# A transformer block with 32 routed experts on eight cores: the last pair's outputs combined expert by expert, and the end of the kernel by column halves

## The edit

Before, the units under experts 2p+2 and 2p+3 were those of the pair (2p, 2p+1), and the 16 of the last pair (30, 31) stood at the end. Now the pair (28, 29) is combined in 12 units under expert 30; under expert 31 come its last 4 units, which take expert 30 along (three experts in one sum), and 12 units of expert 30 alone; the end has 16 units of expert 31 alone, all of column half 0 first. The down weights lie in two buffers by column halves, so that the first half of `down` waits for one buffer only. For expert 31 the second half of `down` stands between the units 7 and 8 of the end. There the units take three pairs of PSUM banks in turn; every third unit is copied out by ScalarE to `tmpY` and added by GpSimd, the others by VectorE from PSUM. The stores are 16 of a tile's column half, in the order of the units.

```diff
--- before.py
+++ after.py
@@ -166,6 +166,7 @@
         Sg = cv(T2 + 2 * KB, 2 * KB, BF16).rearrange("p (j s) -> p j s", j=8)
         AT = [cv(T2 + 4 * KB + i * KB, KB, BF16).rearrange("p (f s) -> p f s", f=4) for i in range(2)]
         Aa = [cv(T2 + 6 * KB + i * KB, KB, BF16) for i in range(2)]
+        tmpY = [cv(T2 + 8 * KB + i * 4 * KB, 4 * KB) for i in range(2)]
         XeT = [cv(T2 + 8 * KB + i * 4 * KB, 4 * KB, BF16).rearrange("p (c s) -> p c s", c=16) for i in range(2)]
         assert T2 + 16 * KB <= 207 * KB
 
@@ -283,6 +284,8 @@
         s_Y1 = sem("moe_Y1")
         s_cm = sem("moe_comb_mm")
         s_acc = sem("moe_acc")
+        s_cpy = sem("moe_last_copy")
+        s_accp = sem("moe_acc_pool")
         s_out = sem("out_store")
 
 
@@ -338,17 +341,40 @@
 
 
 
-        def slices(ex):
+        def units_of(ex):
 
             if ex < 2:
                 return []
+            p = ex // 2 - 1
+            if ex == NEXP - 2:
+                return [((2 * p, 2 * p + 1), j, hf) for j in range(6) for hf in range(2)]
+            if ex == NEXP - 1:
+                return [((2 * p, 2 * p + 1, ex - 1), j, hf) for j in range(6, 8) for hf in range(2)] + [((ex - 1,), j, hf) for j in range(6) for hf in range(2)]
             if ex == NEXP:
-                return [(NEXP // 2 - 1, j) for j in range(8)]
-            return [(ex // 2 - 1, (ex % 2) * 4 + j) for j in range(4)]
-
-        def slice_end(ex, hf):
-
-            return 8 * (ex - 1) + hf - 1
+                return [((ex - 1,), j, hf) for hf in range(2) for j in range(8)]
+            return [((2 * p, 2 * p + 1), (ex % 2) * 4 + j, hf) for j in range(4) for hf in range(2)]
+
+        def unit_base(ex):
+
+            return sum(len(units_of(x)) for x in range(ex))
+
+        def units_end(ex, hf):
+
+            return unit_base(ex + 1) + hf - 1
+
+        LAST = unit_base(NEXP)
+
+        def by_pool(n):
+
+            return n % 3 == 2
+
+        def n_pool(n):
+
+            return sum(by_pool(x) for x in range(n))
+
+        def n_dve(n):
+
+            return LAST + n - n_pool(n)
 
         def pool_program(e):
             done = 0
@@ -404,6 +430,13 @@
                     else:
                         for q in range(2):
                             e.dma_start(out=dst[:, q * 2048:(q + 1) * 2048], in_=wx_d[ex, j][:, q * 2048:(q + 1) * 2048]).then_inc(w8sem(ex, j), 16)
+            for n, (xs_, j, hf) in enumerate(units_of(NEXP)):
+                if by_pool(n):
+                    k = n_pool(n)
+                    e.wait_ge(s_acc, LAST)
+                    e.wait_ge(s_cpy, k + 1)
+                    e.tensor_tensor(out=x1[:, j, hf * 1024:(hf + 1) * 1024], in0=x1[:, j, hf * 1024:(hf + 1) * 1024], in1=tmpY[k % 2], op=ALU.add).then_inc(s_accp, 1)
+
         def sync_program(e):
             for i in range(16):
                 if i >= 5:
@@ -427,10 +460,13 @@
             e.dma_start(out=wr3, in_=wr_d.rearrange("p (k n) -> p k n", k=16)).then_inc(s_p9c, 16)
             e.dma_start(out=brB, in_=brB_d).then_inc(s_p9c, 16)
             e.dma_start(out=g2T, in_=g2T_d).then_inc(s_p9c, 16)
-            for i in range(8):
-                e.wait_ge(s_acc, 16 * 15 + 2 * (i + 1))
-                e.dma_start(out=out_d[i * 128:(i + 1) * 128, :], in_=x1[:, i, :]).then_inc(s_out, 16)
-            e.wait_ge(s_out, 128)
+            for n, (xs_, i, hf) in enumerate(units_of(NEXP)):
+                if by_pool(n):
+                    e.wait_ge(s_accp, n_pool(n) + 1)
+                else:
+                    e.wait_ge(s_acc, n_dve(n) + 1)
+                e.dma_start(out=out_d[i * 128:(i + 1) * 128, hf * 1024:(hf + 1) * 1024], in_=x1[:, i, hf * 1024:(hf + 1) * 1024]).then_inc(s_out, 16)
+            e.wait_ge(s_out, 256)
 
         def tensor_program(e):
             e.wait_ge(s_cdve, 1)
@@ -731,7 +767,7 @@
                 elif ex == 2:
                     e.wait_ge(s_Y0 if hf == 0 else s_Y1, 1)
                 else:
-                    e.wait_ge(s_acc, slice_end(ex - 1, hf))
+                    e.wait_ge(s_acc, units_end(ex - 1, hf))
 
             def gather(ex, hf):
                 psG = psf(2 * hf, 2)
@@ -746,7 +782,7 @@
                 t.then_inc(s_ga, 1)
 
             def gateup(ex):
-                units = [(pair, j, hf) for pair, j in slices(ex) for hf in range(2)]
+                units, done = units_of(ex), 0
                 e.wait_ge(s_Xe, 2 * ex + 2)
                 for j in range(4):
                     w3 = w8buf(ex, j).rearrange("p (k n) -> p k n", k=8)
@@ -764,8 +800,10 @@
                         t = e.matmul(ps[:, bank, :], XeT[ex % 2][:, c_, :], w3[:, k, :], start=(c_ == 0), stop=(c_ == 15))
                         if k == 7:
                             t.then_inc(s_gu, 1)
-                        if k % 4 == 3 and units:
-                            combine(ex, *units.pop(0))
+                        if k % 4 == 3:
+                            while done < len(units) * (2 * j + k // 4 + 1) // 8:
+                                combine(ex, done, 2 * units[done][2], *units[done])
+                                done += 1
 
             def a_tr(ex):
                 e.wait_ge(s_Aa, ex + 1)
@@ -776,35 +814,30 @@
                     t = e.transpose(psA[:, fc, :], Aa[ex % 2][:, fc * 128:(fc + 1) * 128], ident_bf)
                 t.then_inc(s_atr, 1)
 
-            def down(ex):
-                wl3 = slot8[w8slot(4)].rearrange("p (k n) -> p k n", k=2)
-                wh3 = slot8[w8slot(5)].rearrange("p (k n) -> p k n", k=2)
-                e.wait_ge(s_AT, ex + 1)
-                e.wait_ge(s_w8[w8slot(4)], w8_count(ex, 4))
-                e.wait_ge(s_w8[w8slot(5)], w8_count(ex, 5))
-                for hf in range(2):
-                    if ex + 1 < NEXP:
-                        e.wait_ge(s_Xe, 2 * (ex + 1) + hf + 1)
-                    else:
-                        e.wait_ge(s_acc, slice_end(ex, hf))
-                    for fc in range(4):
-                        wsrc = wl3 if fc < 2 else wh3
-                        for nn in range(2):
-                            n = hf * 2 + nn
-                            t = e.matmul(ps[:, 2 * hf + nn, :], AT[ex % 2][:, fc, :], wsrc[:, fc % 2, n * 512:(n + 1) * 512], start=(fc == 0), stop=(fc == 3))
-                    t.then_inc(s_dn, 1)
-
-            def combine(ex, pair, j, hf):
-                if j % 4 == 0:
+            def down(ex, hf):
+                w3 = slot8[w8slot(4 + hf)].rearrange("p (k n) -> p k n", k=4)
+                if hf == 0:
+                    e.wait_ge(s_AT, ex + 1)
+                e.wait_ge(s_w8[w8slot(4 + hf)], w8_count(ex, 4 + hf))
+                if ex + 1 < NEXP:
+                    e.wait_ge(s_Xe, 2 * (ex + 1) + hf + 1)
+                else:
+                    e.wait_ge(s_acc, units_end(ex, hf))
+                for fc in range(4):
+                    for nn in range(2):
+                        t = e.matmul(ps[:, 2 * hf + nn, :], AT[ex % 2][:, fc, :], w3[:, fc, nn * 512:(nn + 1) * 512], start=(fc == 0), stop=(fc == 3))
+                t.then_inc(s_dn, 1)
+
+            def combine(ex, n, bank, experts, j, hf):
+                if n < 2 or (ex == NEXP and j == 0):
                     e.wait_ge(s_Y0 if hf == 0 else s_Y1, ex)
-                k = 16 * pair + 2 * j + hf
-                if k >= 2:
+                k = unit_base(ex) + n
+                if ex < NEXP and k >= 2:
                     e.wait_ge(s_acc, k - 1)
                 for nn in range(2):
-                    n = hf * 2 + nn
-                    for q in range(2):
-                        x = 2 * pair + q
-                        t = e.matmul(ps[:, 2 * hf + nn, :], SgT[x % 8][:, j, :], Yb[x % 4][:, n * 512:(n + 1) * 512], start=(q == 0), stop=(q == 1))
+                    c0 = hf * 1024 + nn * 512
+                    for x in experts:
+                        t = e.matmul(ps[:, bank + nn, :], SgT[x % 8][:, j, :], Yb[x % 4][:, c0:c0 + 512], start=(x == experts[0]), stop=(x == experts[-1]))
                 t.then_inc(s_cm, 1)
 
             sgt_tr(0)
@@ -818,10 +851,24 @@
                 a_tr(ex)
                 if ex + 1 < NEXP:
                     gather(ex + 1, 1)
-                down(ex)
-            for pair, j in slices(NEXP):
-                for hf in range(2):
-                    combine(NEXP, pair, j, hf)
+                down(ex, 0)
+                if ex + 1 < NEXP:
+                    down(ex, 1)
+            last = units_of(NEXP)
+            for n in range(16):
+                if n == 8:
+                    down(NEXP - 1, 1)
+                if n == 0:
+                    e.wait_ge(s_Aa, NEXP)
+                elif n == 1:
+                    e.wait_ge(s_SgT, NEXP)
+                elif n == 2:
+                    e.wait_ge(s_Y0, NEXP)
+                elif by_pool(n):
+                    e.wait_ge(s_cpy, n_pool(n))
+                else:
+                    e.wait_ge(s_acc, n_dve(n - 3) + 1)
```

(41 more changed lines are left out.)

## What the kernel has to compute

```python
def reference(x, ...):                      # x [4, 2048, 2048] float32
    h = rms_norm(x, norm1_g)
    z = h @ w_in                            # u, v, q, k, va, forget logits, two gates
    y_sgu = chunked_sgu(u, v, ...) @ w_proj_sgu
    y_fox = forgetting_attention(q, k, va, f_logit, ...) @ w_proj_fox
    x = x + (g_sgu * y_sgu + g_fox * y_fox) @ w_out
    h2 = rms_norm(x, norm2_g)
    return x + hierarchical_moe(h2, ...)

def hierarchical_moe(h, w_rg, b_rg, w_re, b_re, w_g, w_u, w_d):   # 32 experts in 4 groups
    # each token: its best group, and in it the two best of 8 experts (grp, top_i, w_top)
    ...
    def expert_block(args):                 # 128 routed tokens of one expert
        xi, e = args
        return (jax.nn.silu(xi @ w_g[e]) * (xi @ w_u[e])) @ w_d[e]   # 2048 -> 512 -> 2048
    ...
    y = jnp.zeros((T + 1, D), jnp.float32).at[buf_tok].add(yb * buf_gate[:, None])[:T]
    return y
```

## Where the time went without the edit

| | |
|---|---|
| Measured time, median of 3 runs | 2139.06 us (2138.48 to 2139.82) |
| The profiled execution | 2136.12 us, span of its slowest core 2134.6 us |
| Spans of the 8 cores | 2115.0 to 2134.6 us |
| Busy: TensorE matmul / VectorE / ScalarE / GpSimd | 89% / 42% / 21% / 12% of the span |
| Chain that ended last | TensorE 53%, DMA 35%, VectorE 4%, issue 4% |
| TensorE L807 (combine) | 1024 matmuls, 275.2 us busy |
| VectorE L1224 (add) | 256 adds of 128x1024, 312.1 us busy, mean 1221 ns |
| TensorE L764 (gate, up) | idle before it 93.2 us, of which weights by DMA 91.3 us |
| TensorE L794 (down) | idle before it 19.0 us, of which weights by DMA 17.8 us |
| Stores of the output | 8 of 1024 KB, median 5.3 us from issue to landing |

### One profiled run, no edit

How to read it: one execution, slowest core, us unless ns; L and a number is a source line. 1 busy time by engine, 2 the same in 40 slices (tenths; PEclk the granted TensorE clock), 3 DMA queues, 4 the chain that set the end, 5 groups by cost and what they waited for, 6 DMA issues and landing times.

```text
span 2134.6 us, 33126 instructions; the slowest of 8 cores (2115.0 to 2134.6 us)
## 1 busy us (share of the span) xinstructions
PE 1906.4 (89%) x13084; PEld 1052.8 (49%) x13084; DVE 887.8 (42%) x1364; ACT 456.1 (21%) x702; POOL 260.3 (12%) x496
## 2 busy tenths in 40 slices
PE   3899899889999999999995888888888989888886
PEld 2444454565444444444475555445545555545552
DVE  4711021121271220222244455555565656665555
ACT  4642004784332111010131111011111111101110
POOL 0001001000111001100100211111111111111110
PEclk9999899999999999999986999999999999999999
DMA  9999969999999999989997999999999999999997
GB/s 269 205 111 127 126 102 119 135 122 115 153 111 153 139 138 137 133 177 202 133 123 121 172 202 200 207 212 198 214 217 209 216 214 214 216 218 223 210 217 235
DMA packets 70373, 370.64 MB, mean 174 GB/s; under 512 B 9456, under 2 KB 9584, under 8 KB 54512
## 3 DMA queue, kind: packets, MB, share of 16 engines
q0 software_dynamic: 63600, 330.37, 92.4%
q1 hardware_dynamic: 6624, 38.16, 5.3%
HBM read 615.99 MB, written 82.84 MB: 327 GB/s over the span
## 4 chain that ended last, share of the span: by engine, by line
PE 53%; DMA 35%; DVE 4%; issue 4%; ACT 1%; POOL 1%; DVEq 0%; SPq 0%; ACTq 0%; POOLq 0%
DMA arena<-wx 34%; PE ps L642 10%; PE ps L672 6%; PE ps L488 5%; PE ps L657 5%; PE ps L764 4%; PE ps L469 4%; PE ps L807 3%; PE ps L586 3%; PE ps L523 3%; PE ps L558 2%; DMA arena<-xp 2%; PE ps L540 2%; PE ps L694 2%; PE ps L745 1%
## 5 line engine op out<-in xcount | busy, mean ns | idle before, releaser
L1224 DVE TENSOR_TENSOR arena<-arena,ps 128x1024 f32<-128x1024 f32 x256 | 312.1, 1221 | 186.6 <-PE ps L807 185.0
L764 PE MATMUL ps<-arena 128*128 128x512 bf16 x1024 | 273.4, 393 | 93.2 <-DMA arena<-wx 91.3
L807 PE MATMUL ps<-arena 128*128 128x512 bf16 x1024 | 275.2, 393 | 4.0 <-DVE arena L1224 2.5
L745 PE MATMUL ps<-arena 128*128 128x128 bf16 x4096 | 241.0, 220 | 1.9 <-issue 1.9
L745 PEld LDWEIGHTS ps<-arena 128*128 128x128 bf16 x4096 | 232.8, 98 | 2.5 <-issue 2.3
L642 PE MATMUL ps<-arena 128*128 128x512 bf16 x1024 | 224.4, 382 | 0.4 <-ACT arena L905 0.4
L764 PEld LDWEIGHTS ps<-arena 128*128 128x128 bf16 x1024 | 98.7, 100 | 236.0 <-issue 136.9
L406 POOL DMA_DIRECT2D arena<-wx x242 | 128.7, 541 | 689.7 <-PE ps L794 377.0
L807 PEld LDWEIGHTS ps<-arena 128*128 128x128 bf16 x1024 | 102.1, 101 | 137.8 <-issue 28.1
L642 PEld LDWEIGHTS ps<-arena 128*128 128x128 bf16 x1024 | 100.5, 98 | 123.0 <-issue 4.3
L1220 DVE CAST arena<-ps 128x1024 bf16<-128x1024 f32 x64 | 78.4, 1225 | 161.2 <-PE ps L745 161.2
(11 more groups left out here) (175 smaller groups left out, 1900.6 us busy)
## 6 DMA issues: line engine op xcount, KB each, us to landing
arena<-wx POOLq DMA_DIRECT2D x242, 512.0 KB, 22.0
wb<-wx POOLq DMA_DIRECT2D x71, 1024.0 KB, 29.0
arena<-wb POOLq DMA_DIRECT2D x71, 1024.0 KB, 25.3
arena<-wd POOLq DMA_DIRECT2D x104, 512.0 KB, 17.8
arena<-xo SPq DMA_DIRECT2D x16, 1024.0 KB, 12.6
arena<-xp SPq DMA_DIRECT2D x8, 1024.0 KB, 19.3
out<-arena SPq DMA_DIRECT2D x8, 1024.0 KB, 5.3
arena<-g1B SPq DMA_DIRECT2D x1, 1024.0 KB, 10.6
```

Source lines behind the costliest of these rows:

```text
L745: t = e.matmul(psG[:, cc * 128:(cc + 1) * 128], h2[:, j, c_ * 128:(c_ + 1) * 128], Sm[:, j, :], start=(j == 0), stop=(j == 7))
L764: t = e.matmul(ps[:, bank, :], XeT[ex % 2][:, c_, :], w3[:, k, :], start=(c_ == 0), stop=(c_ == 15))
L807: t = e.matmul(ps[:, 2 * hf + nn, :], SgT[x % 8][:, j, :], Yb[x % 4][:, n * 512:(n + 1) * 512], start=(q == 0), stop=(q == 1))
L1224: e.tensor_tensor(out=x1[:, j, hf * 1024:(hf + 1) * 1024], in0=x1[:, j, hf * 1024:(hf + 1) * 1024], in1=psf(2 * hf, 2), op=ALU.add).then_i ...
```

## Expected

TensorE, VectorE and stores filling the DMA engines were taken to limit the last two experts in turn. 2139 + 10 (later product) - 2 (tail) = 2147, less 1 for down waits: 2146 us, range 2138 to 2151.

## Timing with the edit

Run time went up by 0.51%.

The changed kernel takes 2151.01 us, the median of 15 runs, where the kernel before took 2140.83 us in 15 runs beside it. The ratio is 1.0051 with an interval of 1.0036 to 1.0066: about 10.9 us slower. (Runs in which one die was held at a lower clock stand in the medians but are left out of every ratio, so the 10.9 us is not the difference of the medians.)

The account below looks back on a forecast made before the run.

Parts of the forecast that it names:

- the moved adds weren't hidden: Under experts 30 and 31: TensorE waits only 0.57 us for a weight, then VectorE adds; the product starts about 10 us later.
- that term: Adds ahead of expert 31's product: +3.5 us under expert 30, +6.3 under expert 31, about 10 us together.
- the end gives back 1 to 2 us: After expert 31's product: earlier first store and smaller last store shorten the tail by 1 to 2 us.
- The gap of 1 to 2 us: In the tail: second down half, its ScalarE copy and first GpSimd add leave the in-order stores a 1 to 2 us hole.
- The 21 us: Stores at the end: 8.39 MB at about 400 GB/s take 21 us, however fast the adds are.
- the 1 us taken off for the down waits: At the waits of the down matmuls: small gains, 1 us off the total.
- the larger term: Adds put in front of expert 31's product: the product starts about 10 us later.
- The strongest other way: Expert 30's extra work hides in waits, half stores run at 426 GB/s: tail gives back 8 to 10 us, 2135 us; faster 0.10.
- the down weights by halves gain about nothing: Down weight loads: halves free about nothing earlier, since the loads run the DMA engines full there.

## Review

### Why the prediction was right in its direction and short in its size

**Main cause.** The adds moved out of the end were put in front of the last expert's SiLU product, which everything after it waits for. With the old end put back (units tile by tile, whole rows stored) and the moved adds kept, the kernel is 7.3 us slower than before (ratio 1.0034, 1.0016 to 1.0051), two thirds of the loss of 10.9 us. The rest is the stores by column halves: put alone into the kernel before they cost 3.7 us (1.0017, 1.0008 to 1.0026). Written to contiguous blocks instead, which puts the values in other places and so is no fix as it stands, the changed kernel is 3.9 us less slow, a difference whose intervals overlap but that the traces bear out: from the start of that product to the end of the span it takes 34.45 us instead of 38.5 in the mean of the eight cores. With both taken out the ratio is 0.9997 (0.9986 to 1.0007).

**That the moved adds weren't hidden: right, and shown.** The forecast said that TensorE has next to no waiting left under expert 30 and that VectorE would become the limit under expert 31. In the trace after, VectorE adds for 16.25 us without a break under expert 31, and TensorE waits 0.54 us for it before a unit's matmuls, where each add had waited for TensorE before. In six of the eight cores the products of experts 30 and 31 now stand 31.97 us apart, the same to the hundredth, where they stood 25.8 to 28.5 us apart before. It doesn't matter that VectorE is busy only 42% of the span: in that stretch it has no time left.

**The size of that term: too large, 10 us forecast, 7.3 us in time and 7.7 us (3.1 + 4.6) in the traces.** Under expert 31 the forecast was +6.3 us; from its first gate matmul to its product the slowest core takes 22.05 us instead of 16.80, +5.25 us, and the eight cores show +4.6 in the mean from product to product. One add was put at 1.25 us, from 15 adds in 18.71 us of the end before; but each of those had waited for its matmuls, and the new stretch has adds that wait for nothing: fourteen take 16.25 us, 1.16 us each. Under expert 30 the forecast was +3.5 us; the eight cores show +3.1 in the mean from the product of expert 29 to that of 30.

**That the end gives back 1 to 2 us: wrong, the step that failed.** The forecast took the start of the stores from the rows, and that came out: the first store leaves 9.3 us after the product in the mean, against 9.5 forecast and 12.5 before. The gap of 1 to 2 us that it gave the stores behind the first GpSimd add is of the right kind: the DMA share of core 2 is 0.73 in the first full 5 us of its stores, 1.35 us missing. It then took 21 us for the stores, 8.39 MB at about 400 GB/s, whatever their shape and whatever the neighbouring core does. They took 29.2 us from first issue to end instead of 24.05 before, at 222 to 267 GB/s in the slowest core while its neighbour stored too. So the end became 2.0 us longer, where it was to become 1 to 2 us shorter. The 21 us were too few for any shape: with contiguous stores the same stretch takes 25.3 us, since two cores storing at once then move 337 to 406 GB/s each. By its own terms, 9.5 + 21 + 1 to 2 us, the end would have been about 3 to 4 us shorter than the 35.3 us of the slowest core before, and only 1 to 2 were put down. With contiguous stores product to end is 34.45 us, 2.1 us shorter than before, so it is the shape of the stores that turned this term's sign. The forecast had seen that DMA was the limit there, and still changed the DMA's pattern at no price.

**The errors partly cancel, and the total is near by luck.** The adds came out 2.7 us under their term, the end about 4 us over it, the 1 us taken off for the down waits isn't seen, and the kernel before took 2140.83 us and not 2139: 2146 - 2.7 + 4 + 1 + 1.8 = 2150.1 us, where 2151.01 us was measured, just above the range of 2138 to 2151. The direction stood on the larger term, and that one was understood.

**The strongest other way, faster by 4 us, didn't come.** It needed the extra work under expert 30 to hide in waits and half stores at 426 GB/s. Under expert 30 3.1 us showed. Half stores reached 383 to 420 GB/s while the neighbouring core stored nothing, and with both storing they fell below 300 in most stretches.

**That the down weights by halves gain about nothing: right, but the 1 us put down for them isn't seen.** From the first gate matmul of expert 0 to the product of expert 29, where the two kernels differ in this layout alone, the eight cores take 870.5 us before and 870.1 us after in the mean. In that stretch the waits for weights at `down` fell from 12.7 to 1.1 us and those at `gateup` rose from 91.5 to 100.2 us: where the weights come by DMA no faster, a later wait took most of it up. No run has this layout alone; the stretch is read from one execution of each kernel.

**The adds on GpSimd make no difference that can be told.** With all 16 adds of the end on VectorE the ratio is 1.0036 (1.0022 to 1.0049) beside 1.0051 (1.0036 to 1.0066). A GpSimd add takes 2.32 us against 1.22, but the stores outlast both engines: with all adds on VectorE, they were done at 2124.0 us in a core whose span ended at 2138.9 us.

### What to carry to other kernels

Before work is moved out of the end into an earlier stage, add up the receiving engine's work in that very stretch: adds at 1.16 us each in front of a product that all wait for cost 7.3 us here, and an end that the stores bound gave nothing back for being rid of them. Where a stretch is bound by stores, the number, size and above all the address pattern of the stores is the thing to price; finer stores start earlier, and that was worth 3.2 us here and lost 5.2 us again. Read the neighbouring core's rows too, and more than one pair: a pattern that is full speed for a core alone was half of it here in most pairs at work, and not in all.

### What the runs showed of the hardware

- Rates in stretches of 5 us with a DMA share of 0.97 or more, over all runs. Stores of 128 rows by 4 KB at a row pitch of 8 KB moved 383 to 420 GB/s while the pair's other core moved nothing, and with both storing 177 to 380 GB/s in each core, mostly under 300. Stores of the same 4 KB pieces to one contiguous block moved 337 to 406 GB/s with both storing, and whole rows of 8 KB 339 to 413 GB/s. So the pitch cost only where both cores of a pair stored, and there not always: of 14 pairs that overlapped for over 11 us, two kept 347 GB/s or more. What in the memory makes it so, and what spared those two, was not tried. The DMA share is 0.97 to 1.10 at 177 GB/s as at 428: it shows engines that are occupied, not bytes that flow.
- The Trainium skill, HBM Reference, section "Specifications (TRN2)", says that a core streaming alone gets about 425 GB/s and each of a pair about 358. The kernel before is near it (419 to 428 GB/s alone, 341 to 413 with both storing); stores of half rows mostly fall well under that share.
- The Trainium skill, DMA: Bandwidth & Descriptors, section "Latency and other measured facts", tells of copies that run at about half rate when rows lie 4 or 8 MiB apart, and advises padding the pitch or contiguous tiles. The pitch here is 8 KB; contiguous blocks took the mean time from first store to end from 29.2 to 25.3 us.
- An add of 128x1024 float32 from PSUM shows a mean of 1.22 us, but a row of adds that wait for nothing goes at 9.14/8 = 1.14 to 16.25/14 = 1.16 us each: their records overlap.
